# Reordering the mixer iterations and the attention norms of a hybrid decoder block

## The edit

- In an iteration of the mixer the output projection of block `it - 2` comes ahead of the convolution of block `it - 1`. LayerNorm of block `it - 2` moves to the input projection of iteration `it`; its transposes move from the first two groups of that projection to its last two, and the SiLU with them.
- The memory is normalized and transposed in the last iteration, in the places that blocks 1 to 7 have in the iterations before theirs; memT, KT and wqt change places in SBUF.
- The norms of the attention phase: the first ones come before the VW evictions, with a root of two tiles at a time; after that each tile is normalized 3 ahead and squared 4 ahead (before: 4 and 5), and the square comes after the probabilities are copied out. For the last tiles the order is set by `sqs` and `norms`.
- The first load of w_in waits for the third block of x, as do the second part of `vecs` and the pooling weights; the loads of w_down are issued two attention tiles sooner; the first group of each down projection waits for the last activation only ahead of its last matmul; the last SiLU of the gate comes ahead of a square.

```diff
...
         wk = alloc([128, KD, D], BF16, o)
+        KT = alloc([128, KD, BT], BF16, o)
+        memT = alloc([128, KD, BT], BF16, o)
         wqt = alloc([128, KD, D], BF16, o)
-        memT = alloc([128, KD, BT], BF16, o)
-        KT = alloc([128, KD, BT], BF16, o)
         A = alloc([128, 2, KD, D], BF16, o)
...
+        def sqs(t):
+
+            n = NTILE
+            return {n - 4: (n, n + 1), n - 3: (n + 2,), n - 2: (n + 3,), n - 1: ()}.get(t, (t + 4,))
+
+        def norms(t):
+
+            n = NTILE
+            return {n - 3: (n, n + 1), n - 2: (n + 2,), n - 1: (n + 3,)}.get(t, (t + 3,))
+
...
                     mms(bk[:], [(w_in[:, 2 * c + 1, k, :], h[:, k, :]) for k in range(KD)]).then_inc(*m_val.ev((b, c)))
-                    if b >= 2 and c < 2:
-                        ytrans(b - 2, c)
                 for g in range(4):
...
                         transposes("mix", (b + 1) * 4 + g)
+                    else:
+                        transposes("mem", g)
+                    if b >= 2 and g >= 2:
+                        ytrans(b - 2, g - 2)
...
                     mms(bk[:], [(wk[:, k, c * 128:(c + 1) * 128], memT[:, k, :]) for k in range(KD)]).then_inc(*m_k.ev(c))
+                    if c in (2, 3):
+                        ytrans(NB - 2, c - 2)
...
                         e.wait_ge(*d_wdn.at(0))
-                    e.wait_ge(*fgt.at((b, NFF - 1)))
+                    e.wait_ge(*fgt.at((b, NFF - 2)))
                 i, hf = g // 2, g % 2
                 bk = bank(("dn", b, g), xd, (b, g))
-                mms(bk[:], [(actT[b % 2][:, j, i * 128:(i + 1) * 128], wdn[:, j, hf * 512:(hf + 1) * 512]) for j in range(NFF)]).then_inc(*m_dn.ev((b, g)))
+                for j in range(NFF):
+                    if g == 0 and j == NFF - 1:
+                        e.wait_ge(*fgt.at((b, j)))
+                    ins = e.matmul(bk[:], lhsT=actT[b % 2][:, j, i * 128:(i + 1) * 128], rhs=wdn[:, j, hf * 512:(hf + 1) * 512],
+                                   start=(j == 0), stop=(j == NFF - 1))
+                ins.then_inc(*m_dn.ev((b, g)))
...
                     fold_pool()
-                if it >= 1:
-                    conv(it - 1)
                 if it >= 2:
                         wout(it - 2, g)
+                if it >= 1:
+                    conv(it - 1)
             conv(NB - 1)
-            ytrans(NB - 2, 0)
-            ytrans(NB - 2, 1)
-            for i in range(4):
-                transposes("mem", i)
             keys()
...
                         load_next(it + 2, c - 2)
-                    if it >= 2 and c >= 2:
-                        silu(it - 2, c - 2)
+                    if it + 1 == NB and c >= 2:
+                        normed("mem", c - 2, xin[:, c - 2, :])
                 for g in range(4):
...
                         load_next(it + 2, g + 2)
+                    if it + 1 == NB and g < 2:
+                        normed("mem", g + 2, xin[:, g + 2, :])
+                    if it >= 2 and g >= 2:
+                        silu(it - 2, g - 2)
                 if it == 2:
                     fold_pool()
-            normed("mem", 0, xin[:, 0, :])
-            normed("mem", 1, xin[:, 1, :])
-            silu(NB - 2, 0)
-            silu(NB - 2, 1)
-            normed("mem", 2, xin[:, 2, :])
-            normed("mem", 3, xin[:, 3, :])
             for c in range(0, KD, 2):
                 e.copy(out=KT[:, c, :], in_=PB["k", c][:]).then_inc(*kte.ev(c))
+                if c == 2:
+                    silu(NB - 2, 0)
+                    silu(NB - 2, 1)
             silu(NB - 1, 0)
...
                 e.copy(out=VT[:, c, :], in_=PB["vt", c][:]).then_inc(*vte.ev(c))
-            for u in range(4):
+            for u in range(2):
                 e.wait_ge(*xw.at((NB - 1, 2 * u + 1)))
                 square("att", u, xrow(slot(u)))
+            for u in range(2):
+                e.wait_ge(*xw.at((NB - 1, 2 * u + 5)))
+                square("att", u + 2, xrow(slot(u + 2)))
+                normed("att", u, xrow(slot(u)))
             for s in range(2):
...
                     e.copy(out=VW[:, s, kk, 0:512], in_=PB["vw", s, kk, 0][:]).then_inc(*vwe.ev((s, kk)))
-                    u = (s * KD + kk - 4) // 2
-                    if kk % 2 == 0 and 0 <= u < 4:
-                        normed("att", u, xrow(slot(u)))
-            e.wait_ge(*d_xb[slot(4)].at(("att", 4)))
-            square("att", 4, xrow(slot(4)))
+                    if (s, kk) == (1, 2):
+                        normed("att", 2, xrow(slot(2)))
             for t in range(NTILE):
                 exps(t)
-                if t + 4 < NTILE:
-                    normed("att", t + 4, xrow(slot(t + 4)))
-                if t + 5 < NTILE + 4:
-                    e.wait_ge(*d_xb[slot(t + 5)].at(ahead(t + 5)))
-                    square(*ahead(t + 5), xrow(slot(t + 5)))
+                for u in norms(t):
+                    if u < NTILE:
+                        normed("att", u, xrow(slot(u)))
                 probs_out(t)
+                for u in sqs(t):
+                    e.wait_ge(*d_xb[slot(u)].at(ahead(u)))
+                    square(*ahead(u), xrow(slot(u)))
             for b in range(NB):
...
                             square("ffn", t, xrow(4 + t % 4))
+                    if n == NB * NFF - 1:
+                        gate_silu(n)
                     if b and j in DOWN_AT and DOWN_AT.index(j) % 2:
...
                         square("fin", (b - 1) * 4 + i, xrow(i))
-            gate_silu(NB * NFF - 1)
             for i in range(4):
...
                         table(8 + 4 * it + c)
+                    if it >= 2:
+                        layernorm(it - 2, 2 * c)
+                        layernorm(it - 2, 2 * c + 1)
                     if c == (2, 1, 1)[min(it, 2)] if it < 3 else c == 0:
...
                             root("mem", 0, 4)
-                if it + 1 < NB:
-                    for i in range(4):
+                for i in range(4):
+                    if it + 1 < NB:
                         evict("mix", (it + 1) * 4 + i, hT[:, (it + 1) % 2, :, i * 128:(i + 1) * 128], V_GMIX)
+                    else:
+                        evict("mem", i, memT[:, :, i * 128:(i + 1) * 128], V_GMEM)
                 if it == 0:
...
                         e.tensor_copy(w_out[:, 4 + g, 512:1024], PB["pw", g, 1][:]).then_inc(*pwed.ev(g))
+                for g in range(8):
+                    if it >= 2:
+                        wout_add(it - 2, g)
                 if it >= 1:
                         conv_out(it - 1, q)
-                for g in range(8):
-                    if it >= 2:
-                        wout_add(it - 2, g)
-                    if it >= 1:
-                        layernorm(it - 1, g)
-            for h in range(2):
-                for i in range(2 * h, 2 * h + 2):
-                    evict("mem", i, memT[:, :, i * 128:(i + 1) * 128], V_GMEM)
-                for q in range(2 * h, 2 * h + 2):
-                    conv_out(NB - 1, q)
+            for g in range(8):
+                layernorm(NB - 2, g)
+            for q in range(4):
+                conv_out(NB - 1, q)
             for c in range(1, KD, 2):
...
             for g in range(8):
+                if g == 5:
+                    root("att", 0, 2)
                 wout_add(NB - 1, g)
...
                     if s == 0 and kk == 1:
-                        root("att", 0, 4)
-            root("att", 4, 1)
+                        root("att", 2, 2)
             softmax(0)
...
                     att_add(t - 1)
-                if t + 4 >= NTILE:
-                    normed(t + 4 - NTILE)
-                if t + 5 < NTILE + 4:
-                    root(*ahead(t + 5), 1)
+                for u in norms(t):
+                    if u >= NTILE:
+                        normed(u - NTILE)
+                for u in sqs(t):
+                    root(*ahead(u), 1)
             att_add(NTILE - 1)
...
             e.tensor_scalar(out=mask, in0=mask, scalar1=0.5, scalar2=None, op0=ALU.mult).then_inc(*cst.ev("mask"))
-            for i in range(6):
-                if i < 4:
+            for i in range(4):
+                if i >= 2:
                     e.wait_ge(*d_xin[i].at(("mix", i)))
+                    load_win(i - 2)
+            for i in range(2, 6):
                 load_win(i)
...
             e.wait_ge(*m_vw.at((1, 7, 1)))
-            for i in range(NFF // 2):
-                e.wait_ge(*xo.at((2 * i + 2, 1)))
-                e.dma_start(out=wdn[:, 2 * i:2 * i + 2], in_=dw_down[:, 2 * i:2 * i + 2]).then_inc(*d_wdn.ev(0, 16))
+            for t in range(NTILE):
+                if t >= 1 and t % 2 == 1 and t // 2 < NFF // 2:
+                    i = t // 2
+                    e.wait_ge(*xo.at((t - 1, 1)))
+                    e.dma_start(out=wdn[:, 2 * i:2 * i + 2], in_=dw_down[:, 2 * i:2 * i + 2]).then_inc(*d_wdn.ev(0, 16))
             for b in range(NB):
...
```

(6 more changed lines are left out.)

## What the kernel has to compute

```python
def conformer_conv_mixer(u, dw_w, dw_b, ln_g, ln_b):
    val, gate = jnp.split(u, 2, axis=-1)
    h = val * jax.nn.sigmoid(gate)
    h = causal_depthwise_conv(h, dw_w, dw_b)      # width 31
    h = layernorm(h, ln_g, ln_b)
    return jax.nn.silu(h)

h = rmsnorm(x, norm_mix_g)
u = h @ w_in                                      # 1024 -> 1536
y_conv = conformer_conv_mixer(u[..., :1024], ...) # 512 channels
y_pool = pooling_mixer(u[..., 1024:], pool_w, pool_scale)
x = x + jnp.concatenate([y_conv, y_pool], -1) @ w_out
h = rmsnorm(x, norm_xattn_g)
mem_n = rmsnorm(mem, norm_mem_g)                  # 256 memory tokens
x = x + memory_cross_attention(h, mem_n, w_q, w_kv, w_o)   # 4 heads
h = rmsnorm(x, norm_ffn_g)
x = x + conv_ffn(h, w_up, dw_w, dw_b, w_down)     # D_FF 2816, width 3
out = rmsnorm(x, norm_final_g)
```

## Where the time went without the edit

| | |
|---|---|
| median of the runs | 1690.95 us |
| profiled execution: its own time / its span | 1690.21 / 1688.6 us |
| spans of the 8 cores | 1675.4 to 1688.6 us |
| TensorE (PE) busy | 1591.6 us, 94% |
| VectorE (DVE) busy | 1135.7 us, 67% |
| ScalarE (ACT) busy | 773.8 us, 46% |
| GpSimd (POOL) busy | 552.6 us, 33% |
| chain that ended last, by engine | PE 78%, DVE 7%, DMA 6%, issue 5% |

### Its profile

How to read it: one execution, slowest core, us unless ns; L and a number is a source line. 1 busy time by engine, 2 the same in 40 slices (tenths; PEclk the granted TensorE clock), 3 DMA queues, 4 the chain that set the end, 5 groups by cost and what they waited for, 6 DMA issues and landing times.

```text
span 1688.6 us, 30011 instructions; the slowest of 8 cores (1675.4 to 1688.6 us)
## 1 busy us (share of the span) xinstructions
PE 1591.6 (94%) x8616; PEld 770.2 (46%) x8616; DVE 1135.7 (67%) x2357; ACT 773.8 (46%) x1555; POOL 552.6 (33%) x798
## 2 busy tenths in 40 slices
PE   4879999998999999989999999999999999999987
PEld 2345555555434444444444444444444444444433
DVE  3656555546556676767977778777786786777754
ACT  3433333321346666646654454544544544444431
POOL 5756665534000000003433333333232343343320
PEclk9989999999999999999999999999999999999999
DMA  8667888858965899857635555546455555564411
GB/s 190 158 138 161 190 201 189 200 122 174 199 144 144 194 219 200 212 146 251 196 128 145 183 160 160 172 154 195 155 161 178 167 160 172 150 175 137 138 53 73
DMA packets 140658, 280.50 MB, mean 166 GB/s; under 512 B 75888, under 2 KB 82032, under 8 KB 139632
## 3 DMA queue, kind: packets, MB, share of 16 engines
q1 hardware_dynamic: 129504, 228.77, 47.3%
q0 software_dynamic: 5808, 30.94, 12.7%
q10 hardware_dynamic: 5184, 18.88, 3.6%
HBM read 240.01 MB, written 59.77 MB: 178 GB/s over the span
## 4 chain that ended last, share of the span: by engine, by line
PE 78%; DVE 7%; DMA 6%; issue 5%; POOL 2%; ACT 2%; DVEq 0%; SPq 0%; ACTq 0%; POOLq 0%
PE pmb L285 68%; DMA t<-x 4%; PE pmb L334 3%; PE pmb L356 3%; PE pmb L360 3%; DVE t L843 2%; DMA x<-t 1%; DVE t L776 1%; DVE t L698 1%; PE ptb L413 1%; PE ptb L293 1%; DVE t L800 1%; ACT t L508 0%; DVE t L700 0%; DVE t L696 0%
## 5 line engine op out<-in xcount | busy, mean ns | idle before, releaser
L285 PE MATMUL pmb<-t,t 128*128 128x512 bf16 x6280 | 1383.8, 382 | 29.0 <-DVE t L720 6.1
L285 PEld LDWEIGHTS pmb<-t,t 128*128 128x128 bf16 x6280 | 613.6, 98 | 767.1 <-issue 53.4
L843 DVE SCALAR_TENSOR_TENSOR t<-pmb,t,t 128x511 f32<-128x511 f32 x352 | 262.0, 744 | 107.9 <-POOL t L1045 82.5
L566 ACT ACTIVATE t<-pmb,t 128x512 f32<-128x512 f32 x352 | 275.0, 784 | 76.4 <-PE pmb L285 76.3
L1053 POOL TENSOR_TENSOR t<-t 128x512 bf16<-128x512 f32 x176 | 232.5, 1321 | 200.8 <-ACT t L572 145.7
L846 DVE SCALAR_TENSOR_TENSOR t<-pmb,t,t 128x510 f32<-128x510 f32 x352 | 263.5, 748 | 38.5 <-DVE t L843 2.3
L497 ACT ACTIVATE t<-t 128x1024 bf16<-128x1024 f32 x132 | 139.4, 1056 | 217.7 <-DVE t L805 173.8
L1045 POOL TENSOR_TENSOR t<-t,t 128x2 f32<-128x2 f32 x264 | 68.2, 258 | 439.4 <-ACT t L566 378.7
L805 DVE TENSOR_TENSOR t<-pmb,t 128x512 f32<-128x512 f32 x192 | 131.6, 688 | 110.9 <-PE pmb L285 76.3
L572 ACT ACTIVATE t<-t 128x512 f32<-128x512 f32 x176 | 110.5, 628 | 73.6 <-DVE t L846 73.4
L565 ACT COPY t<-pmb 128x2 f32<-128x2 f32 x264 | 41.4, 157 | 172.0 <-PE pmb L285 171.9
(11 more groups left out here) (81 smaller groups left out, 964.9 us busy)
## 6 DMA issues: line engine op xcount, KB each, us to landing
t<-wub SPq DMA_DIRECT2D x176, 512.0 KB, 4.5
t<-x SPq DMA_DIRECT2D x124, 512.0 KB, 7.5
x<-t SPq DMA_DIRECT2D x60, 512.0 KB, 6.1
t<-x ACTq DMA_DIRECT2D x32, 512.0 KB, 6.4
out<-t SPq DMA_DIRECT2D x32, 512.0 KB, 5.6
wub<-w_up POOLq DMA_DIRECT2D x22, 512.0 KB, 8.4
t<-w_down POOLq DMA_DIRECT2D x11, 512.0 KB, 9.0
t<-t SPq DMA_DIRECT2D x32, 136.0 KB, 4.8
```

Of the source, the lines that this page charges most:

```text
L285: ins = e.matmul(out, lhsT=l, rhs=r, start=(i == 0), stop=(i == n - 1))
L566: e.activation(out=aGV[n % NA][:, xi, :], in_=bk[:], func=AF.Identity, scale=vcol(V_FW + ch * 3 + 2), bias=vcol(V_FB + ch)).then_inc(*fa.e ...
L843: e.scalar_tensor_tensor(out=a[:, 1:512], in0=bk[:, 0:511], scalar=vcol(V_FW + ch * 3 + 1), in1=a[:, 1:512], op0=ALU.mult, op1=ALU.add).th ...
```

## Expected

TensorE, busy 1591.6 of 1688.6 us, was taken as the bound, leaving some 97 us idle to win. Gains 9 + 6 + 4 + 5 + 3 = 27 us, 24 after late weight loads, gave 1667 us, range 1656 to 1682.

## Measured

Change in run time: +1.2%.

The changed kernel takes 1708.43 us (median) against 1690.55 us before: the ratio is 1.0118 (95% interval 1.0097 to 1.0139), so it is slower by about 18 us. The forecast was 1667 us.

A forecast was written before the change was run, and what follows sets the result against it.

The forecast's parts named there:

- the loads of x: In attention, squaring a row block one tile later, after the probabilities' copy, gives these loads about 7 us more: 5 us gained.
- The third iteration of the mixer: TensorE's 11.89 us wait for transposes of the normalized convolution falls to 4 to 5 us, ScalarE still held by an x load.
- the danger that the forecast had named: VectorE late within an input projection: TensorE waits some 3 us in each of six iterations; with late weights, 1700 us.
- For the mixer: Moving the convolution behind the output projection, with its LayerNorm beside the next input projection, gains 9 us in all.
- Steady iterations: In mixer iterations other than the third, a SiLU wait of about 0.8 us before the output projection replaces 1.4.
- Memory as a ninth block: Memory transposes hidden in the eighth iteration remove gaps of 1.24 and, ahead of the keys, 2.97 us: 6 us gained.
- First norms before the folded values: Attention's start: removes the gap before first scores and part of that before first probability transposes (2.33, 3.60 us): 4 us.
- The last down projection: At the last down projection, behind attention, the change gains 1 us.
- The start: At the start of the kernel, the change gains 1 us.

## Afterwards

### Why the prediction was wrong

The forecast was 1667 us, faster; the kernel took 1708.43 us against 1690.55. The main cause is the new order of the norms within attention. From the first tile's transposes of the probabilities to the last tile's, attention took 278.7 us in place of 232.2 (medians of the cores), 46.5 us more, while all the rest gained 28.4 us. With the attention part alone undone the kernel took 1672.74 us, 1.3% under the kernel before.

**The step that failed.** In attention each row block of x is squared by ScalarE some tiles ahead, VectorE takes the reciprocal root of the sum, and ScalarE scales the block by it. The prediction took the later square, one tile less ahead and behind the copy of the probabilities, as pure slack for the loads of x, worth 5 us. It looked at what the square waits for and not at who waits for the square. Two rings closed, chains of waits in which the last step of one tile (or two) releases the first step of the next:

- *The order on ScalarE.* VectorE's next instructions after a tile are the root of that square and then, in its fixed order, the maxima of the next tile's scores. Behind the copy, the square starts only after TensorE's transposes, and the transposes of the next tile need the scaling that follows those maxima. One turn is 8.60 us (605.62 to 614.22) where TensorE has 7.35 us of work. Moving the square behind the copy in the kernel before, and nothing else, made 1724.11 us of about 1692, with attention at 267.6 us. In the changed kernel VectorE stands idle for 1.97 us before the root, and ScalarE for 2.08 us before the copy, with the square behind it in its queue; with the square ahead of the copy at the same lead, ScalarE waited for no load of x in attention, so it was not the load that held it. The Trainium skill's page "TensorE: Matmul & The Clock Gate", section "Architectural detail: the array is 16× 32×32, not 1× 128×128", has the queues of ScalarE and VectorE as strictly first in, first out; by that rule the square can't pass the copy, and the trace agrees with these 2.08 us.
- *The lead in SyncE's queue.* The transposing DMA of tile t + 4 stands behind the store of tile t, which waits for that tile's sums. With tiles normalized 4 ahead, in the same kind of queue, TensorE waited at most 1.8 us for transposing DMAs on any core between 500 and 760 us, with 3 ahead 9.1 to 14.1 us. With the square put back ahead of the copy and the lead left at 3, such a DMA was issued at 618.58 us and let the scores start 9.92 us later; its rows had been ready at 612.8 us. Two tiles took 18.6 us there, and 16.5 and 16.8 us in the turns on either side. This ring alone kept attention at 262.4 us; with the stores moved to GpSimd as well it was 244.6 us. The Trainium skill's "DMA: Bandwidth & Descriptors", section "Anatomy of one DMA — SWDGE (gpsimd) path", says that a DMA's wait for a semaphore happens on the engine that issues it, before dispatch; the trace agrees, since each transposing DMA was issued 0.47 to 0.48 us after the store ahead of it (618.10 and 618.58, 625.47 and 625.94). The 11 us that were left over the 233.5 us of the larger leads are not settled: there the loads of x in the same queue still waited for stores to land (129.8 to 149.4 us on each core in attention), with the transposing DMAs behind them.

The rings have nearly the same length, so opening one gives little: the order put back alone left 1696.46 us, the stores moved alone 1706.13 us, and a root shorter by 0.8 us moved waits from the first ring (28.8 to 9.7 us) into the second (14.1 to 27.4 us). Their losses therefore don't add: 35 us of the order alone (267.6 against 232.2) and 29 us of the lead alone (262.4 against 233.5, with the new first norms) make 45 to 46 together.

**What the loads of x were worth.** Forecast: 5 us. In the kernel before, 31 turns of 7.35 us are 227.9 us of the 232.2 between the marks, so some 4 us could be won there at most. The waits did go: ScalarE's for loads of x in attention (15.3 us in 10 waits on the profiled core) vanished, and TensorE's for the exponentials behind them fell from 5.6 us in 2 waits to 1.0 in one. Against that stand the 46.5 us that the rings took.

**The third iteration of the mixer.** Forecast: TensorE's wait of 11.89 us for the transposes of the normalized convolution shrinks to 4 or 5. Measured: 1.7 us gained by that iteration's end, 0.2 of it from the start. Both kernels stand there on a load of x that lands at about 105 us and holds ScalarE; now much the same time is waited in pieces, 1.55, 3.80 and 3.10 us and smaller ones. The 3.10 us are the danger that the forecast had named, VectorE late with its evictions behind LayerNorm (3.07 us of its last step, then 2.28 us of evictions), though in this one iteration only. No run tested the iteration by itself. For the mixer the forecast also added up wrongly: 7 to 8 us here and six times 0.6 make 10.5 to 11.5 us, not 9.

**The other steps.** Steady iterations: 0.6 us each were forecast, with a SiLU wait of 0.8 us in place of 1.4; the iteration went from 47.1 to 46.6 us, and the new wait is 0.83 us. In these VectorE was not late. Memory as a ninth block: 6 us forecast; the eighth iteration and the way to the keys gained 9.2 us, 0.6 or so of it its own steady share, and the 2.97 us ahead of the keys are gone. First norms before the folded values: 4 us forecast; on the profiled core, of 16.6 us gained to the first transposes of the probabilities 12.9 lie before the keys, which leaves 3.8, and on the median of the cores it is more, 7.6 us (these transposes at 498.1 us with the attention part undone, at 490.5 us with it). The last down projection, forecast at 1 us, gave more: the wait of 4.30 us ahead of it is gone, and the whole stretch behind attention is 7.7 us shorter, of which some 3 us are not traced to a step. The start gave 0.2 us in place of 1: the first transposes came at 14.61 us in place of 20.92, but the next iteration's projection at 58.46 in place of 58.68, since TensorE then waited for w_in and the next blocks of x instead (1.46 and 6.30 us). Together all but the loads of x gained 28.4 us where the forecast had 22 (27 less the 5 for these loads): more at the keys, the first norms and the end, and less in the mixer.

### What to carry to other kernels

Before an instruction is moved later on its engine, follow its result: here a square that needed nothing new had a root, and behind that root in VectorE's order the maxima of the next tile, waiting for it. Write down each ring (what must end in this tile before the same step of the next can start), on engines and DMA queues alike, and compare its length with the work of the busiest engine; where a lead is cut by a tile, look at what stands ahead of the transfer in its queue: a store that waits for results, or a load that waits for a store to land. If putting one part back recovers little, look for a second ring of the same length before the theory is dropped.

### What was not expected of the hardware

- Twelve dependent VectorE instructions on 128x1 take 0.14 to 0.16 us each by their own time and 0.26 to 0.27 us from start to start, 3.06 us in all (608.54 to 611.60); as a link of a ring they cost more than two 1024-column passes of ScalarE (1.01 and 1.06 us).
- A kernel bound by a ring of engine waits is very even: attention took 267.2 to 268.4 us on the 8 cores with the order ring alone, and 236.0 to 257.6 us with the square ahead of the copy and the stores on GpSimd, where loads and transposing DMAs set the last waits.
- Issuing the stores from GpSimd took 18 us off attention (262.4 to 244.6 us) with the same bytes moved; what it removed was a place in a queue.
- In one execution, four cores, two of each die (2, 3, 6 and 7), had granted clocks of 0.77 to 0.83 of full speed in each 50 us from 50 to 200 us, and the others 0.92 to 1.00; they came to the first mark of attention about 20 us later (508.6 to 511.9 against 486.4 to 491.4 us).
